# Pool's last round of expert blocks written out behind its loop, without token loads for blocks past the end

## The chip, the core and the metric

The kernel runs on one core of a Trainium2 chip. The metric is the device time of one execution in microseconds (us); lower is better. The kernel before was timed three times: 2335.83, 2337.03 and 2338.58 us, median 2337.03 us.

## What is computed

Two layers of a hybrid mixer over 256 latent tokens and 256 context tokens of width 1024. Each layer has a token mixer and then a mixture of experts: a router gives every token two of 16 experts, and the tokens of an expert are put into blocks. A layer's experts compute, cut to what matters here:

```python
flat_e = top_idx.reshape(-1)                  # two experts for each token
...
padded = (counts + MOE_BLOCK - 1) // MOE_BLOCK * MOE_BLOCK
...
def run_block(args):
    tok, e = args
    xb = h_pad[tok]
    return (jax.nn.silu(xb @ w1[e]) * (xb @ w3[e])) @ w2[e]
...
return jnp.zeros((N + 1, D), y.dtype).at[buf_tok].add(y)[:N]
```

How many blocks there are is known only when the router has run. In layer 0 the experts see 512 tokens, in layer 1 only the 256 latent tokens.

## The kernel before

The kernel is written engine by engine, with semaphores set by hand; the order of an engine's work is the order of its code. A block is 32 rows (BLK) with at least one block for each expert.

The stage "route" ends with VectorE (DVE) writing the running number of blocks by expert into expert_blocks (`blocks`, L1436 and L1437), with a scatter of the tokens into the HBM buffer `dispatched` (`xbuf`) by GpSimd (POOL, L1539), and with a meeting of TensorE (PE), ScalarE (ACT) and VectorE (`meet`, L303: each drains and adds to the semaphore `met`, then waits until it is complete; the drain is L301).

The stage "experts" goes block by block:

- PE (`expert_block`, L851) multiplies a block with w1 and w3 (L833), then with w2 (L842). The loops over blocks run inside a static loop over the 16 experts.
- ACT copies the tokens of the next block from one of four slots of token_blocks (`next_tokens`, L1117) and counts that in `x_cur`; behind its loop it drains and adds 4 (L1140).
- VectorE copies a finished block into one of four slots of output_blocks (L1468) and counts that in `y_sb`; behind its loop it drains and adds 4 (L1469).
- SyncE (SP) queues the weights of later experts as blocks are done (L512 to L523), and at the end brings back the tokens that it had put aside (L523).
- POOL moves tokens in and results out, four slots in turn: `slot_step` (L1561). A step for block b waits until ACT has copied block b, loads block b + 4 into the same slot (`load_x`, L1548, four DMAs of 32 KB from `dispatched` into token_blocks), passes the tokens of block b + 2 on to ACT once they have landed, waits for the result of block b, and stores it (`store_y`, L1553, four DMAs of 32 KB from output_blocks into the HBM buffer expert_out). Then it waits for an older store of the next slot and lets VectorE use that.

A round is four steps. The number of rounds is the number of blocks divided by four, rounded up (L1559). The first round is written out (L1578), the others are a loop (L1580). The steps of the last round load blocks 4 past themselves, which are all past the end, and the last round can have steps for blocks that do not exist: they store a slot of output_blocks into rows of expert_out that nobody reads. ACT's and VectorE's 4 extra counts let these steps run. Behind the loop POOL waits until every load and every store has landed (L1583 to L1585), does a one-element instruction (L1587), waits for the meeting, and gathers the results of each token by indirect DMA (L1591), two for each tile of 128 tokens. VectorE waits for these gathers, weights and adds them (L1477, L1478, L1484); PE turns the sums. Then comes layer 1, whose first weights SP queues when all gathers of layer 0 have landed (L450), or the final norm.

Of the kernel before, what the change touches and what calls it, by code (L numbers as in the profile page):

```python
# [19 lines left out]
P = 128  # L20
# [14 lines left out]
NE, NG, EPG = 16, 4, 4  # L35
FF = 1024
BLK = 32
MAXB = TOK * 2 // BLK + NE
SLOTS = 4
SPLIT = (1,)  # L40
PICKED = 2
# [4 lines left out]
I32 = mybir.dt.int32  # L46
ALU = mybir.AluOpType
# [27 lines left out]
def q_tiles(l):  # L75
    return 4 if l < DEPTH - 1 else 2
# [50 lines left out]
def build(nc, x, c, ctx, c_ctx, w_ada, b_ada, norm1_w, norm2_w, w_in, w_gk_up, b_gk, gla_norm_w, rpb,  # L127
# [5 lines left out]
    with ExitStack() as cm:  # L133
        def sb(name, shape, dt=F32):
            return cm.enter_context(nc.sbuf_tensor(name, shape, dt))

        def sem(name):
            return cm.enter_context(nc.semaphore(name))
# [90 lines left out]
        waited = sb("waited", [1, DEPTH])  # L229
        warm = sb("table_loads", [1, 8])  # L230
        slot = sb("choice_slots", [P, 4, 2], I32)
        blocks = sb("expert_blocks", [P, 2, NE], I32)

        ps = cm.enter_context(nc.psum_tensor("ps", [P, 8, 512], F32))

# [47 lines left out]
        x_landed = [[sem(f"x_landed_{l}_{s}") for s in range(SLOTS)] for l in range(DEPTH)]  # L283
        y_stored = [[sem(f"y_stored_{l}_{s}") for s in range(SLOTS)] for l in range(DEPTH)]
# [11 lines left out]
        def met_at(l, stage):  # L296

            return MODS_MET + 3 * (1 + len(STAGES) * l + STAGES.index(stage))

        def arrive(eng):  # L300
            eng.drain().then_inc(met, 1)  # L301

        def meet(eng, value):  # L303
            arrive(eng)
            eng.wait_ge(met, value)
# [847 lines left out]
        def _(dve):  # L1153
            own = [0]

            def link(ins):

                own[0] += 1
                ins.then_inc(chain["dve"], 1)
                dve.wait_ge(chain["dve"], own[0])  # L1160
# [112 lines left out]
            for l in range(DEPTH):  # L1273
                m, TQ, NQ = moe[l], q_tiles(l) * P, q_tiles(l)
# [38 lines left out]
                for h in range(GH):  # L1313
# [19 lines left out]
                    for i in range(7):  # L1333
                        for d in range(2):
                            dve.wait_ge(g_ds, 14 * n + 2 * i + d + 1)
                            b = ps[:, 2 * d + i % 2, 0:DV]
# [9 lines left out]
                    for i in range(gate_fill(l, h, 0)[1], gate_fill(l, h, 4)[1] + 1):  # L1346
                        b = G[:, i, h // 2 * 512:h // 2 * 512 + 512].rearrange("p (a e) -> p a e", a=2)
# [30 lines left out]
                def R(a, n, split=None):  # L1378
                    v = rt[:, a:a + n]
                    return v if split is None else v.rearrange("p (i e) -> p i e", e=split)  # L1380
# [48 lines left out]
                cnt, nbf, inc, base, pos = R(780, NE), R(796, NE), R(812, NE), R(828, NE), R(848, N, NE)  # L1429
# [19 lines left out]
                                                  over(R(912 + 4 * c_, NQ), PICKED * BLK), ALU.is_equal)  # L1449
                link(ins)  # L1450
                nc.vector.tensor_tensor(hot[:, 0, 0:NQ, :], hot[:, 0, 0:NQ, :], hot[:, 1, 0:NQ, :], ALU.add).then_inc(r_hot, 1)
                meet(dve, met_at(l, "route"))


# [2 lines left out]
                total = dve.value_load(blocks[0:1, 0, NE - 1:NE], min_val=1, max_val=MAXB)  # L1457
# [42 lines left out]
        @block.gpsimd  # L1500
        def _(pool):
            nc.gpsimd.memset(zero, 0.0).then_inc(chain["pool"], 1)
            pool.wait_ge(chain["pool"], 1)
            pool.dma_start(rp.rearrange("l h r w -> (l h r) w").rearrange("(a b) w -> a (b w)", b=2), zero[0:120, 0:2 * RPAD]).then_inc(s_rpz, 16)
            pool.wait_ge(s_rpz, 16)
            for l in range(DEPTH):
                pool.dma_start(rp[l, :, :, GRID_W - WIN_C:GRID_W + WIN_C - 1].rearrange("h r w -> (h r) w"),
                               rpb[l].rearrange("h r w -> (h r) w")).then_inc(s_rp, 16)
            pool.wait_ge(met, MODS_MET)
            pool.wait_ge(s_rp, 32)  # L1510

            def copy_bias(l):
                src = rp[l, :, WIN_R - GROWS:WIN_R + GROWS - 1, :].rearrange("h r w -> h (r w)").rearrange("(a h) n -> a h n", a=1)
                pool.dma_start(rx[l].rearrange("c h r w -> c h (r w)"), src.to_broadcast([GRID_W, NH, RW * RPAD])).then_inc(s_rx, 16)

            copy_bias(0)

            def zero_fill(buf, rows, done):

                with pool.Fori(0, rows // (2 * P)) as r:  # L1520
                    for a in range(2):
                        pool.dma_start(buf[bass.ds(r * (2 * P) + a * P, P), :], zero).then_inc(s_zfill, 16)
                    pool.wait_ge(s_zfill, 32 * r + (16 * done + 32))
                if rows % (2 * P):
                    pool.dma_start(buf[rows - P:rows, :], zero).then_inc(s_zfill, 16)
                    pool.wait_ge(s_zfill, 16 * (done + rows // P))

            zero_fill(xbuf, XROWS, 0)
            zero_fill(ybuf, YROWS, XROWS // P)
            pool.wait_ge(s_zfill, ZFILLS)  # L1530
            pool.wait_ge(s_rx, 16)
            copy_bias(1)
            for l in range(DEPTH):
                m, NQ = moe[l], q_tiles(l)
                pool.wait_ge(r_slot, l + 1)
                pool.wait_ge(r_natc, QT0[l] + NQ)
                for i in range(NQ):
                    for c_ in range(2):
                        pool.indirect_dma_start(xbuf, bass.IndirectOffsetOnAxis(slot[:, i, c_:c_ + 1], 0), h2ns[l][:, i, :], None,  # L1539
                                                ).then_inc(m["scattered"], 16)  # L1540
                pool.wait_ge(r_pickc, l + 1)
                pool.sem_inc(m["x_here"], PICKED)
                pool.wait_ge(met, met_at(l, "route"))
                pool.wait_ge(m["scattered"], 32 * NQ)

                def load_x(b, s):
                    for q in range(4):
                        pool.dma_start(xblk[32 * q:32 * q + 32, 256 * s:256 * s + 256],  # L1548
                                       xbuf[bass.ds(b * BLK, BLK), 256 * q:256 * q + 256]).then_inc(x_landed[l][s], 16)

                def store_y(b, s):
                    for q in range(4):
                        pool.dma_start(ybuf[bass.ds(b * BLK, BLK), 256 * q:256 * q + 256],  # L1553
                                       yblk[32 * q:32 * q + 32, 256 * s:256 * s + 256]).then_inc(y_stored[l][s], 16)

                for s in range(PICKED, SLOTS):
                    load_x(s, s)
                total = pool.value_load(blocks[0:1, 0, NE - 1:NE], min_val=1, max_val=MAXB)
                rounds = (total + (SLOTS - 1)) // SLOTS  # L1559

                def slot_step(r, s, first):  # L1561

                    b = SLOTS * r + s
                    pool.wait_ge(m["x_cur"], b + 1)
                    load_x(b + SLOTS, s)

                    pool.wait_ge(x_landed[l][(s + 2) % SLOTS], 64 * r + 64)
                    pool.sem_inc(m["x_here"], 1)

                    pool.wait_ge(m["y_sb"], b + 1 + AHEAD["y_sb"])  # L1570
                    store_y(b, s)

                    after, wrap = (s + 1) % SLOTS, (s + 1) // SLOTS
                    if wrap or not first:
                        pool.wait_ge(y_stored[l][after], 64 * r + 64 * wrap)
                    pool.sem_inc(m["y_room"], 1)

                for s in range(SLOTS):  # L1578
                    slot_step(0, s, True)
                with pool.Fori(1, rounds) as r:  # L1580
                    for s in range(SLOTS):
                        slot_step(r, s, False)
                for s in range(SLOTS):  # L1583
                    pool.wait_ge(x_landed[l][s], 64 * rounds + 64 * (s >= PICKED))
                    pool.wait_ge(y_stored[l][s], 64 * rounds)  # L1585

                nc.gpsimd.tensor_tensor(waited[:, l:l + 1], ones[0:1, 0:1], ones[0:1, 0:1], ALU.mult)  # L1587
                pool.wait_ge(met, met_at(l, "experts"))
                for i in range(NQ):
                    for c_ in range(2):  # L1590
                        pool.indirect_dma_start(yg[:, 2 * i + c_, :], None, ybuf, bass.IndirectOffsetOnAxis(slot[:, i, c_:c_ + 1], 0),  # L1591
                                                ).then_inc(s_gather[i], 16)
# [55 lines left out]
```

## Time and profile before

| what | value |
|---|---|
| three timed runs | 2335.83, 2337.03, 2338.58 us, median 2337.03 us |
| the profiled execution | 2330.97 us |
| its span, first to last instruction | 2329.4 us, mean granted TensorE clock 0.920 |
| PE matmuls busy | 1947.6 us, 84% |
| VectorE, ACT busy | 462.9 us, 20%; 526.3 us, 23% |
| POOL busy (DMA issues on it included) | 305.3 us, 13% |
| DMA queue of SP (weights) | 501.73 MB, 55.6% of 16 engines' span |
| DMA queue of POOL | 47.90 MB, 5.9% |
| token loads of POOL (L1548) | 272 DMAs of 32 KB |
| result stores of POOL (L1553) | 256 DMAs of 32 KB |
| VectorE instructions of one block (L1463) | 122, two a block: 61 blocks in both layers |

256 stores are 64 steps, 16 rounds; 61 of them are for real blocks. The profile is of one execution, which was 6 us shorter than the median of the timed runs, so differences are worked out inside that execution and then taken off the median. Times in the rows below are from the start of the span.

### The profile page before, as it was taken

The page shows a single profiled execution, that of the slowest core. Times are in us where ns is not written, and L with a number is a line of the kernel's source. Part 1 is how long each engine was busy: PE and PEld are TensorE (multiplying, and loading weights), DVE is VectorE, ACT ScalarE, POOL GpSimd, SP SyncE. Part 2 cuts the span into 40 slices and gives each one's busy share as a digit, 9 for nine tenths or more (in the row PEclk, how much of TensorE's full clock was granted, in tenths as well). Part 3 has the DMA queues.
Part 4 walks back from the last instruction along what each step waited for, and adds up shares of the span by engine and source line. Part 5 has one row for each costly group of instructions (what it writes and reads, how often), then busy time and mean ns, then how long its engine had stood idle before and what let it go on. Part 6 is the DMA issues. An engine that isn't in the chain of part 4 may idle for free.

```text
span 2329.4 us, 42315 instructions
## 1 busy us (share of the span) xinstructions
PE 1947.6 (84%) x17518; PEld 1059.3 (45%) x17518; DVE 462.9 (20%) x1186; ACT 526.3 (23%) x1070; POOL 305.3 (13%) x591
## 2 busy tenths in 40 slices
PE   5999999999996999997777499999997657845662
PEld 3444455544443555554443344455785323422331
DVE  3114333320024111110000512334213000000002
ACT  3053333300003222221111205334202111201111
POOL 0110000000001333332222100000000312211112
PEclk8999999999997999998898599999998879977885
DMA  9985211032345799899996856121576999999982
GB/s 325 344 294 190 88 65 37 23 133 79 126 180 214 292 408 404 334 407 409 409 408 255 224 181 214 39 73 37 199 301 240 387 412 406 407 413 416 416 329 68
DMA packets 163337, 593.31 MB, mean 255 GB/s; under 512 B 33404, under 2 KB 35892, under 8 KB 146580
## 3 DMA queue, kind: packets, MB, share of 16 engines
q1 hardware_dynamic: 117524, 501.73, 55.6%
q0 software_dynamic: 24896, 47.90, 5.9%
q10 hardware_dynamic: 20800, 41.94, 5.0%
q8 instruction: 95, 1.56, 0.3%
q14 instruction: 22, 0.18, 0.0%
HBM read 558.37 MB, written 36.85 MB: 256 GB/s over the span
## 4 chain that ended last, share of the span: by engine, by line
PE 62%; DMA 24%; SPq 6%; DVE 4%; issue 2%; ACT 1%; POOL 0%; DVEq 0%; POOLq 0%; ACTq 0%
DMA units<-in_w 21%; PE ps L550 20%; PE ps L553 14%; PE ps L833 9%; SPq L427 6%; PE ps L842 5%; PE ps L532 3%; PE ps L562 2%; PE ps L656 2%; DMA units<-in_w_ada 2%; PE ps L673 1%; PE ps L606 1%; PE ps L597 1%; PE ps L627 1%; PE ps L726 1%
## 5 line engine op out<-in xcount | busy, mean ns | idle before, releaser
L833 PE MATMUL ps<-units,expert_block 128*32 128x256 f32 x7808 | 483.3, 401 | 139.9 <-DMA units<-in_w 127.6
L550 PE MATMUL ps<-units 128*128 128x512 f32 (+1 forms) x1408 | 475.0, 499 | 13.7 <-ACT units L1007 8.2
L833 PEld LDWEIGHTS ps<-units,expert_block 128*32 128x32 f32 x7808 | 261.3, 115 | 334.3 <-issue 195.7
L553 PE MATMUL ps<-units 128*128 128x512 f32 x800 | 368.7, 600 | 0.0
L550 PEld LDWEIGHTS ps<-units 128*128 128x128 f32 x1408 | 268.6, 192 | 217.7 <-issue 191.8
L842 PE MATMUL ps<-units,expert_block 128*32 128x256 f32 x3904 | 260.8, 412 | 82.3 <-DMA units<-in_w 82.3
L1553 POOL DMA_DIRECT2D expert_out<-output_blocks x256 | 126.9, 496 | 699.8 <-DVE output_blocks L1468 659.9
L553 PEld LDWEIGHTS ps<-units 128*128 128x128 f32 x800 | 143.2, 190 | 159.7 <-issue 157.4
L842 PEld LDWEIGHTS ps<-units,expert_block 128*32 128x32 f32 x3904 | 124.5, 117 | 187.7 <-DMA units<-in_w 93.4
L1131 ACT ACTIVATE expert_block<-ps 128x128 f32<-128x128 f32 x122 | 33.9, 278 | 532.8 <-PE ps L833 532.8
L1539 POOL DMA_INDIRECT dispatched<-units,choice_slots x12 | 11.8, 982 | 1081.3 <-DVE choice_slots L1444 1078.3
L1463 DVE TENSOR_TENSOR expert_block<-expert_block,ps 128x128 f32<-128x128 f32 x122 | 35.1, 288 | 589.5 <-ACT expert_block L1131 589.5
L532 PE MATMUL ps<-constants,units 128*128 128x128 f32 x498 | 81.9, 308 | 75.3 <-DVE units L1478 54.0
L1548 POOL DMA_DIRECT2D token_blocks<-dispatched x272 | 135.0, 499 | 57.0 <-issue 29.1
L532 PEld LDWEIGHTS ps<-constants,units 128*128 128x128 f32 x498 | 66.1, 159 | 120.3 <-issue 92.8
L989 ACT ACT_TABLE_LOAD x68 | 87.2, 1283 | 4.8 <-issue 1.6
L945 ACT ACTIVATE units<-ps 128x512 f32<-128x512 f32 (+1 forms) x32 | 15.7, 491 | 246.8 <-PE ps L550 246.8
L1465 DVE COPY expert_block<-ps 128x256 f32<-128x256 f32 x61 | 25.9, 425 | 181.9 <-PE ps L532 181.9
L562 PE MATMUL ps<-units,silu_c 128*32 128x128 f32 x1536 | 50.9, 290 | 9.7 <-DMA units<-in_w_ada 8.8
L562 PEld LDWEIGHTS ps<-units,silu_c 128*32 128x32 f32 x1536 | 44.8, 117 | 26.4 <-issue 22.2
L1139 ACT ACTIVATE expert_block<-ps 128x128 f32<-128x128 f32 x61 | 16.9, 278 | 163.8 <-PE ps L532 163.8
L1468 DVE COPY output_blocks<-ps 128x256 f32 x61 | 25.9, 425 | 136.8 <-PE ps L842 136.8
(175 smaller groups left out, 1272.2 us busy)
## 6 DMA issues: line engine op xcount, KB each, us to landing
units<-in_w SPq DMA_DIRECT2D x132, 2048.0 KB, 25.9
units<-in_w SPq DMA_DIRECT2D x30, 4096.0 KB, 41.2
units<-in_w_in SPq DMA_DIRECT2D x26, 2048.0 KB, 9.2
units<-in_w_ada ACTq DMA_DIRECT2D x20, 2048.0 KB, 11.6
token_blocks<-dispatched POOLq DMA_DIRECT2D x272, 32.0 KB, 6.5
units<-in_w_ada SPq DMA_DIRECT2D x4, 2048.0 KB, 18.3
units<-in_w_bo_gla SPq DMA_DIRECT2D x4, 2048.0 KB, 8.5
units<-in_w_out SPq DMA_DIRECT2D x4, 2048.0 KB, 7.9
```

Of the source, the lines that this page charges most:

```text
L427: sp.dma_start(WG[e % 2][:, which, cols], (w1, w3)[which][l, e].rearrange("(p k) n -> p (k n)", k=KT)[:, cols]).then_inc(arrived(l, e, whi ...
L532: return nc.tensor.transpose(dst, src, ident[0:n, 0:n])
L550: mm = nc.tensor.matmul(ps[:, i, 0:N], w[:, k, i * P:(i + 1) * P], src[:, k, 0:N], start=(k == 0), stop=(k == kk - 1), skip_group_check=True)
L553: mm = nc.tensor.matmul(ps[:, BANK[cix, i], :], hTs[l][:, k, i * P:(i + 1) * P], w[:, k, :], start=(k == 0), stop=(k == kk - 1), skip_grou ...
L562: mm = nc.tensor.matmul(dst[32 * j:32 * j + 32, :], csil[:, k, :], w[:, k, j * P:(j + 1) * P], start=(k == 0), stop=(k == KT - 1), skip_gr ...
L656: nc.tensor.matmul(b, gt[t0:t0 + CH, d, 3, (cc // 2) * P:(cc // 2 + 1) * P], V[t0:t0 + CH, cc // 2, h * DV:(h + 1) * DV], start=True, stop ...
L833: mm = nc.tensor.matmul(ps[32 * q:32 * q + 32, 1 + half, 0:2 * P].rearrange("s (w n) -> s w n", w=2), xbT[:, k % 2, k // 2, :], WG[e % 2][ ...
L842: mm = nc.tensor.matmul(ps[32 * q:32 * q + 32, 4, 0:256], hbT[:, k % 2, k // 2, :], W2s[l][e % 2][:, c0:c0 + 256], start=(k == 0), stop=(k ...
L989: nc.scalar.activation(warm[:, j:j + 1], epst[0:1, :], function)
L1463: nc.vector.tensor_tensor(hblk[:, cols], silu_g[:, cols], ps[:, 1 + half, P:2 * P], ALU.mult).then_inc(m["h_sb"], 1)
L1548: pool.dma_start(xblk[32 * q:32 * q + 32, 256 * s:256 * s + 256], xbuf[bass.ds(b * BLK, BLK), 256 * q:256 * q + 256]).then_inc(x_landed[l] ...
L1553: pool.dma_start(ybuf[bass.ds(b * BLK, BLK), 256 * q:256 * q + 256], yblk[32 * q:32 * q + 32, 256 * s:256 * s + 256]).then_inc(y_stored[l] ...
```

## The change

POOL's last round is taken out of the loop and written behind it. Its steps leave out the wait for ACT and the token load; the third and fourth of them also leave out the wait for a landed load. The loop runs one round fewer. The final wait is for stores only. The number of the last round is made from the number of blocks less one, which VectorE writes into a third row of expert_blocks with one more instruction at the end of "route".

```diff
-        blocks = sb("expert_blocks", [P, 2, NE], I32)
+        blocks = sb("expert_blocks", [P, 3, NE], I32)
...
                 nc.vector.tensor_tensor(hot[:, 0, 0:NQ, :], hot[:, 0, 0:NQ, :], hot[:, 1, 0:NQ, :], ALU.add).then_inc(r_hot, 1)
+                nc.vector.tensor_scalar(blocks[:, 2, :], inc, -1.0, None, ALU.add)
                 meet(dve, met_at(l, "route"))
...
-                total = pool.value_load(blocks[0:1, 0, NE - 1:NE], min_val=1, max_val=MAXB)
-                rounds = (total + (SLOTS - 1)) // SLOTS
-
-                def slot_step(r, s, first):
+                before_last = pool.value_load(blocks[0:1, 2, NE - 1:NE], min_val=NE - 1, max_val=MAXB - 1)
+                final = before_last // SLOTS
+
+                def slot_step(r, s, first=False, last=False):
 
                     b = SLOTS * r + s
-                    pool.wait_ge(m["x_cur"], b + 1)
-                    load_x(b + SLOTS, s)
-
-                    pool.wait_ge(x_landed[l][(s + 2) % SLOTS], 64 * r + 64)
+                    if not last:
+                        pool.wait_ge(m["x_cur"], b + 1)
+                        load_x(b + SLOTS, s)
+                    if not last or s + 2 < SLOTS:
+                        pool.wait_ge(x_landed[l][(s + 2) % SLOTS], 64 * r + 64)
                     pool.sem_inc(m["x_here"], 1)
...
                 for s in range(SLOTS):
-                    slot_step(0, s, True)
-                with pool.Fori(1, rounds) as r:
+                    slot_step(0, s, first=True)
+                with pool.Fori(1, final) as r:
                     for s in range(SLOTS):
-                        slot_step(r, s, False)
+                        slot_step(r, s)
                 for s in range(SLOTS):
-                    pool.wait_ge(x_landed[l][s], 64 * rounds + 64 * (s >= PICKED))
-                    pool.wait_ge(y_stored[l][s], 64 * rounds)
+                    slot_step(final, s, last=True)
+                for s in range(SLOTS):
+                    pool.wait_ge(y_stored[l][s], 64 * final + 64)
```

What it does to the order of instructions is seen at two places. The first is POOL in layer 0, between the store of a round's third step and that of its fourth. Before, this is in the loop for every round, the last one too (an ISA row is the register arithmetic for the next DMA's address; the names in brackets are semaphores that are waited for):

```order
L1553 ISA
L1553 DMA expert_out<-output_blocks 32x256
L1548 ISA [waits y_stored_0_3,x_cur_0]
L1548 DMA token_blocks<-dispatched 32x256
L1548 ISA
L1548 DMA token_blocks<-dispatched 32x256
L1548 ISA
L1548 DMA token_blocks<-dispatched 32x256
L1548 ISA
L1548 DMA token_blocks<-dispatched 32x256
L1553 ISA [waits x_landed_0_1,y_sb_0]
L1553 DMA expert_out<-output_blocks 32x256
```

With the change the last round stands behind the loop's branch, and the same place of it reads:

```order
L1554 ISA
L1554 DMA expert_out<-output_blocks 32x256
L1572 REGISTER_ALU [waits y_stored_0_3]
L1554 ISA [waits y_sb_0]
L1554 DMA expert_out<-output_blocks 32x256
L1554 ISA
L1554 DMA expert_out<-output_blocks 32x256
L1554 ISA
L1554 DMA expert_out<-output_blocks 32x256
L1554 ISA
L1554 DMA expert_out<-output_blocks 32x256
L1590 ISA [waits y_stored_0_0]
```

Four token loads with their arithmetic are gone between two stores, and one register instruction stands there; a store still has its arithmetic ahead of each DMA, as in the loop.

The second place is VectorE at the end of "route" in layer 0. With the change it reads as follows; L1452 is new, and the row behind it is the first one after the meeting:

```order
L1443 TENSOR_REDUCE token_blocks<-token_blocks 128x4 [waits own_steps_dve]
L1444 CAST choice_slots<-token_blocks 128x4 [waits own_steps_dve]
L1447 TENSOR_TENSOR output_blocks<-constants,token_blocks 128x256 x2
L1451 TENSOR_TENSOR output_blocks<-output_blocks 128x256 [waits own_steps_dve]
L1452 TENSOR_SCALAR expert_blocks<-token_blocks 128x16
L1457 COPY expert_block<-ps 128x256 [waits xT_ps_0,compute_engines_met]
```

Nothing else moves on VectorE, and nothing on PE, ACT and SP.

## Rows read from the trace of the kernel before

**Rows 1.** The page: the span, and the chain that ended last, by engine.
```profile
span 2329.4 us, 42315 instructions
...
PE 62%; DMA 24%; SPq 6%; DVE 4%; issue 2%; ACT 1%; POOL 0%; DVEq 0%; POOLq 0%; ACTq 0%
```

**Rows 2.** Chain of waits, end of layer 0's experts: start us, us, what.
```profile
1214.12 41.63 DMA units<-in_w
...
1271.56 2.34 PE ps L842 x40
...
1283.71 1.73 DMA expert_out<-output_blocks
...
1290.24 5.96 DMA units<-expert_out,choice_slots
```

**Rows 3.** Timeline of POOL there: start, us, operation, count [idle before <-releaser].
```profile
1233.97 2.26 POOL L1548 DMA_DIRECT2D token_blocks<-dispatched  x4 [0.72 <-issue]
...
1244.87 2.26 POOL L1548 DMA_DIRECT2D token_blocks<-dispatched  x4 [0.25 <-issue]
...
1275.29 2.27 POOL L1553 DMA_DIRECT2D expert_out<-output_blocks  x4 [6.58 <-DVEq L1469]
1277.81 1.69 POOL L1548 DMA_DIRECT2D token_blocks<-dispatched  x3 [0.25 <-issue]
1279.67 0.50 POOL L1548 DMA_DIRECT2D token_blocks<-dispatched  x1 [0.18 <-issue]
1280.41 0.50 POOL L1553 DMA_DIRECT2D expert_out<-output_blocks  x1 [0.24 <-issue]
1282.53 1.67 POOL L1553 DMA_DIRECT2D expert_out<-output_blocks  x3 [1.62 <-issue]
1285.61 0.18 POOL L1587 TENSOR_TENSOR waited<-constants 1x1 f32<-1x1 f32 x1 [1.40 <-DMA expert_out<-output_blocks]
```

**Rows 4.** Timeline of POOL, end of layer 1's experts.
```profile
2240.65 2.27 POOL L1548 DMA_DIRECT2D token_blocks<-dispatched  x4 [0.71 <-issue]
...
2279.83 2.27 POOL L1553 DMA_DIRECT2D expert_out<-output_blocks  x4 [6.52 <-DVEq L1469]
2282.35 2.26 POOL L1548 DMA_DIRECT2D token_blocks<-dispatched  x4 [0.25 <-issue]
2284.86 2.27 POOL L1553 DMA_DIRECT2D expert_out<-output_blocks  x4 [0.24 <-issue]
...
2293.54 0.18 POOL L1587 TENSOR_TENSOR waited<-constants 1x1 f32<-1x1 f32 x1 [1.39 <-DMA expert_out<-output_blocks]
```

**Rows 5.** Chain of waits, ahead of the last two blocks of layer 1.
```profile
2219.63 41.54 DMA units<-in_w
```

**Rows 6.** Timeline of POOL in layer 0, the pause before the one in rows 3.
```profile
1173.40 1.67 POOL L1548 DMA_DIRECT2D token_blocks<-dispatched  x3 [1.62 <-issue]
```

**Rows 7.** Stretches 1214:1256 and 2219:2261: us, engines' busy (x), PEclk, DMA share, GB/s.
```profile
1214.00:1256.00 42.00, 29.68 (x479) 16.36 (x473) 3.43 (x10) 7.10 (x18) 9.44 (x19) 0.94 1.02 411
...
2219.00:2261.00 42.00, 24.03 (x293) 12.33 (x293) 2.00 (x6) 4.13 (x11) 4.10 (x9) 0.80 0.98 392
```

**Rows 8.** Timeline of all engines at the end of "route" in layer 0.
```profile
743.03 0.17 DVE L1436 CAST expert_blocks<-token_blocks 128x16 int32<-128x16 f32 x1
743.12 0.17 DVE L1437 CAST expert_blocks<-token_blocks 128x16 int32<-128x16 f32 x1
...
747.02 6.28 PE L890 MATMUL ps<-units,output_blocks 128*32 128x256 f32 x64 [5.08 <-DVEq L301]
```

**Rows 9.** DMA issues of 1274 to 1287, with the median us to landing.
```profile
expert_out<-output_blocks POOLq DMA_DIRECT2D x8, 32.0 KB, 1.7
```

**Rows 10.** Lines L1553 and then L1548 over the whole span: us to landing.
```profile
DMA to landing us min/median/max: 1.7/5.6/9.4
...
DMA to landing us min/median/max: 1.8/6.5/12.9
```

**Rows 11.** The page: one of the two queues that bring instructions.
```profile
q14 instruction: 22, 0.18, 0.0%
```

## The prediction, made before the changed kernel had run

> **What bounds the kernel now.** I read the page's chain first: it gives PE 62% and DMA 24% of the span, and POOL itself nothing that rounds to 1% [rows 1]. On that alone a change to POOL's queue would be worth nothing. But the share is an average over stages, and "issue", 2% of the chain, is time that stands between one instruction of an engine and its next. So I followed the chain in order of time at the end of layer 0's experts [rows 2]: a weight load ends at 1255.79, PE runs the last blocks until 1273.90, and the next pieces of any length are the landing of a result store (1283.71 to 1285.44) and the landing of a gather (1290.24 to 1296.20). Between 1274 and 1290 PE, ACT and VectorE have nothing to do; the chain runs through POOL.
>
> POOL's timeline says what it does there [rows 3]. The store of the last real block starts at 1275.29. Then come four token loads (1277.81 and 1279.67), a store (1280.41 and 1282.53), a wait for that store's landing, and the one-element instruction at 1285.61, from which the gathers go out. Layer 0 ran 40 steps for 39 blocks, so the loads at 1277.81 fetch tokens for nobody, and so does the store behind them. Layer 1 ran 24 steps for 22 blocks: after the last real store at 2279.83 the pattern of loads and store comes twice, until 2293.54 [rows 4]. In both layers the gathers, the combine and everything later wait for the end of this queue.
>
> **What the change removes.** 32 loads leave, 16 in each layer: those of the steps for blocks 36 to 39 in layer 0 and 20 to 23 in layer 1. Only those behind the last real store lie on the path by their issue.
>
> - Layer 0, one group. From the end of the last real store (1275.29 + 2.27 = 1277.56) to the first DMA of the next store (1280.41) are 2.85 us, of which 0.24 is the store's own arithmetic and stays: 2.61 us go [rows 3].
> - Layer 1, two groups, each 0.25 + 2.26 = 2.51 us [rows 4]: 5.02 us go.
> - The pause in the last store of layer 0. Its second DMA comes 1.62 us after its first has ended [rows 3]; within a group of 2.27 us with four DMAs of 0.50 the usual gap is 0.09, so 1.53 us are extra. The pause before it lies at 1173.40, after the first load of a group [rows 6]. From there to the next I counted POOL's DMAs: 3 loads, a store of 4, six steps of 8, 4 loads and 1 of the store, 60. With the change the same count reaches 3 + 4 + 3 x 8 + 4 x 4 = 47 by the end of the last store. If the pause comes by count, it is not in that store any more: 1.53 us go. If it comes for another reason, none go. I take 1.53, as two pauses at equal counts, and 0 is the other bound.
> - Bandwidth. The loads at 1233.97 and 1244.87 [rows 3] and at 2240.65 [rows 4] run while the last weights stream in, and the chain waits for those weights [rows 2, 5] with the 16 DMA engines at a share of 1.02 and 0.98 [rows 7]. Four loads are 131 KB: 0.32 us at 411 GB/s, twice, and 0.33 us at 392 GB/s, 0.97 us together. The other bound is 0, if the weights are held by something else than bytes. I take 0.97, as the share leaves no room for extra bytes.
> - The other removed loads (1266.45, 2270.99 and so on) lie where POOL waits for VectorE, 6.58 and 6.52 us ahead of the last real stores [rows 3, 4]: nothing. The waits for ACT and for landed loads had long been fulfilled: nothing.
>
> **What it adds.** VectorE's new instruction is one more of 128x16 at the end of "route", where PE waits for VectorE's drain (5.08 us [rows 8]). Two such instructions without a wait between them start 0.09 us apart [rows 8]; twice that is +0.18 us (bounds 0.09 and the full duration of 0.17 each). POOL's load of the block number reads another row of the same tile, and its division is simpler: nothing. The last round's steps are new code for steps that ran in the loop before. The order shows one arithmetic row ahead of each DMA, as in the loop, so I keep 2.27 us for a store; the written-out first round shows no such row and is the reason for a lower bound, worked out below.
>
> **What is late next.** Where the load was, the next store follows; its landing (1.73 us [rows 2], median 1.7 in this stretch [rows 9]) stays as the last wait. The gathers wait besides for the meeting, which PE, ACT and VectorE have reached once the last block is copied, before the last real store starts. So the gathers come earlier by the whole sum, and the next layer or the final norm with them.
>
> **The sum.** 2.61 + 5.02 + 1.53 + 0.97 - 0.18 = 9.95 us. Against the profiled execution's own 2330.97 us that gives 2321.0. That execution was 6 us shorter than the median of the three timed runs; no term depends on what made it so, and so I take the same sum off the median: 2337.03 - 9.95 = 2327.1 us.
>
> **A rule against the row.** A POOL load takes 0.50 us of POOL's time, and the next one does not start before: the chain runs from one to the next. The Trainium skill, "DMA: Bandwidth & Descriptors", section "Anatomy of one DMA — SWDGE (gpsimd) path", puts a DMA's fixed 2 us almost wholly on the write's receipt, and gives dispatch some 50 ns and descriptor generation a small, variable time. By that, twelve loads on the path would be worth an estimated 0.6 us and not 7.6. The row is the nearer witness, as it is this very place, and the sum goes by it.
>
> **The rivals.**
>
> *Only issue goes (0.18).* The pause comes at another of the last stores, and the weights do not arrive earlier. Then 2.61 + 5.02 - 0.18 = 7.45 us go: 2329.6 us. For it: one pair of pauses is thin evidence for a count. Against it: rows 7, where there is no free DMA share.
>
> *The half microsecond is a wait (0.13).* If POOL does not work for 0.50 us on each load but is held until the queue behind it has room, or if the landing of the real stores ends the stage anyway, taking the loads away leaves the stage's end where it is, and only bandwidth is gained: 0.97 - 0.18 = 0.79 us, 2336.2 us. For it: over the whole span a store takes 5.6 us to land in the median and 9.4 at most [rows 10], which from 1277.56 would reach as far as 1287. Against it: in this stretch the median is 1.7 us [rows 9], so the queue is empty, and 0.50 us is what each of these DMAs takes in rows 3 and in rows 4 alike. The rule above would have it this way. I put into this case as well that the change fails to do what it says; the loop's bounds speak against that, as they run rounds 1 to 8 and 1 to 4, and the last round follows as number 9 and 5.
>
> *New code has to be brought in (0.05).* The last round is now code that POOL runs once, behind a branch, while in the loop it ran code that it had just run. If its instructions were not there when the last stores are due, POOL would stand still for a transfer in each layer. The trace has no such stop on POOL; a small transfer in it takes between 1.8 and 12.9 us to land [rows 10]. With 12.9 us in both layers: 25.8 - 9.95 = 15.9 us lost, 2352.9 us. It turns the sign from 5.0 us in each layer on, and makes a slower kernel beyond 0.2% from 7.3 us. For it: this is the only thing that gets longer. Against it: the last round begins more than 40 us before its end and waits for VectorE between stores [rows 3, 4], so a stop has to fall behind the last real store, where all DMA engines are nearly idle; the queue named q14 brought instructions 22 times in the whole program [rows 11], far too seldom for anything that a loop's pass or exit would cause each time. The Trainium skill, "Runtime: NRT & Kernel Launch", section "Instruction fetch mechanics", says that code is fetched ahead in sequence and that a taken branch out of the fetched window costs a fetch; by it the written-out round is the safe form and a loop whose body comes to lie across a page's edge is the danger, and rows 11 agree that loops here do not fetch at each pass.
>
> **The numbers.** The forecast's own case has 0.64. Its time and the first rival's lie on the same side, so faster by more than 0.2% (4.7 us, about what a measurement of this kernel can tell from no change) has 0.64 + 0.18 = 0.82; the second rival is within 0.2%: 0.13; the third is slower: 0.05. For the range: the first rival gives 2329.6, with the new VectorE instruction at its full duration 2329.8; at the other end, if the last round's stores go as fast as 4 x 0.50 = 2.00 instead of 2.27 us, five stores on the path (two in layer 0, three in layer 1) are worth up to 1.4 us more: 2325.7. The three timed runs lie 2.75 us apart, and half of that goes on at either end, which gives 2324.3 to 2331.2. I widen it to 2324.0 to 2332.0; the second and the third rival, 0.18 together, are left out.
>
> **What would show it.** On POOL's timeline of the changed kernel: 240 token loads instead of 272; in layer 0 one group of stores right behind the last real store and no load between, in layer 1 two; from the start of the last real store to the one-element instruction about 10.32 - 2.61 - 1.53 = 6.2 us instead of 10.3 in layer 0, and 13.71 - 5.02 = 8.7 instead of 13.7 in layer 1; the next pause of 1.6 us not inside the last stores of layer 0; the weights' last wait ending 0.6 and 0.3 us earlier against the start of the stage; PE behind "route" starting 0.09 us later against VectorE's last large instruction. The forecast is wrong if the stores stand apart by as much as before, if the landing of the last store grows by what the loads gave, if POOL stands still behind the last real store without a wait for a semaphore, or if the gathers start earlier and the combine does not.

## The result and the profile after

The changed kernel takes 2319.68 us (median of four runs, 2319.30 to 2320.16); the kernel before takes 2336.43 us in the same comparison (four runs, 2333.82 to 2338.58; three of them are the runs that the prediction had). The ratio is 0.9942, with a 95% interval of 0.9923 to 0.9961. So it is faster, as forecast, but by 16.75 us between the medians where 9.95 were forecast, and its time lies below the range of 2324 to 2332. The profiled execution took 2319.31 us.

The first view of the profile after is from the page: the span, one of the queues that bring instructions (packets, MB, share), and the chain that ended last, by engine.

```profile
span 2317.7 us, 42211 instructions
...
q14 instruction: 23, 0.19, 0.0%
...
PE 61%; DMA 25%; SPq 6%; DVE 4%; issue 2%; ACT 2%; POOL 1%; DVEq 0%; POOLq 0%; ACTq 0%
```

The chain by engine reads as it did in [rows 1], though 11.7 us of the span are gone: shares of the whole do not show such a change. POOL's timeline at the ends of layer 0's and layer 1's experts does (start, us, line, operation, count, [idle before <-releaser]):

```profile
1259.35 2.25 POOL L1554 DMA_DIRECT2D expert_out<-output_blocks  x4 [16.92 <-DVE output_blocks L1469]
1270.70 2.25 POOL L1554 DMA_DIRECT2D expert_out<-output_blocks  x4 [9.10 <-DVEq L1470]
1273.30 2.25 POOL L1554 DMA_DIRECT2D expert_out<-output_blocks  x4 [0.35 <-issue]
1276.95 0.18 POOL L1590 TENSOR_TENSOR waited<-constants 1x1 f32<-1x1 f32 x1 [1.41 <-DMA expert_out<-output_blocks]
...
2273.24 2.25 POOL L1554 DMA_DIRECT2D expert_out<-output_blocks  x4 [9.14 <-DVEq L1470]
2275.84 2.25 POOL L1554 DMA_DIRECT2D expert_out<-output_blocks  x4 [0.36 <-issue]
2278.44 2.25 POOL L1554 DMA_DIRECT2D expert_out<-output_blocks  x4 [0.36 <-issue]
2282.07 0.18 POOL L1590 TENSOR_TENSOR waited<-constants 1x1 f32<-1x1 f32 x1 [1.39 <-DMA expert_out<-output_blocks]
```

Behind the last real store (1270.70 and 2273.24) stand one and two stores of blocks past the end and no load. From the start of the last real store to the one-element instruction, called the **tail** from here on, are 6.25 us in layer 0 and 8.83 in layer 1. Before they were 10.32 and 13.71 [rows 3, 4]. So 4.07 and 4.88 us left, and the landing (1.41 and 1.39 us) did not grow to take their place.

The chain in order of time has the last waits for weights of both layers (start, us, what), to be read beside 41.63 and 41.54 [rows 2, 5]:

```profile
1212.04 39.99 DMA units<-in_w
...
2213.64 40.91 DMA units<-in_w
```

They fell by 1.64 and 0.63 us; the second is less than the scatter of that wait in the kernels below. The token loads, grouped by their line (count; ns min/median/max), are 240, as they had to be:

```profile
L1549 POOL DMA_DIRECT2D token_blocks<-dispatched x240: 496/498/577, 764.9 to 2212.6; - x120
```

The timeline at the end of "route" has VectorE's added instruction (L1452):

```profile
744.64 0.42 DVE L1451 TENSOR_TENSOR output_blocks<-output_blocks 128x256 f32<-128x256 f32 x1
744.98 0.17 DVE L1452 TENSOR_SCALAR expert_blocks<-token_blocks 128x16 int32<-128x16 f32 x1
...
746.10 4.02 PE L890 MATMUL ps<-units,output_blocks 128*32 128x256 f32 x33 [5.14 <-DVEq L301]
```

PE starts 1.46 us after the start of L1451. In the kernel before that was 1.40 us (745.62, from the same view, to the 747.02 of [rows 8]), so the instruction costs 0.06 us in a layer.

### The profile page after: what moved, and what is told of

Its sections match the earlier page's. It is cut to its first block, busy times and chain, and to the rows that moved or that the text cites. A ratio compares the mean times of both kernels' runs of the same rounds, so it can differ in the third digit from the quotient of the medians.

```text
span 2317.7 us, 42211 instructions
## 1 busy us (share of the span) xinstructions
PE 1945.8 (84%) x17518; PEld 1056.2 (46%) x17518; DVE 463.0 (20%) x1188; ACT 526.4 (23%) x1070; POOL 290.3 (13%) x559
## 3 DMA queue, kind: packets, MB, share of 16 engines
q8 instruction: 95, 1.56, 0.3%
## 4 chain that ended last, share of the span: by engine, by line
PE 61%; DMA 25%; SPq 6%; DVE 4%; issue 2%; ACT 2%; POOL 1%; DVEq 0%; POOLq 0%; ACTq 0%
DMA units<-in_w 21%; PE ps L550 20%; PE ps L553 14%; PE ps L833 9%; SPq L427 6%; PE ps L842 5%; PE ps L532 3%; DMA units<-in_w_ada 2%; PE ps L562 2%; PE ps L656 2%; PE ps L673 1%; PE ps L606 1%; PE ps L597 1%; PE ps L627 1%; PE ps L726 1%
## 5 line engine op out<-in xcount | busy, mean ns | idle before, releaser
L1549 POOL DMA_DIRECT2D token_blocks<-dispatched x240 | 119.4, 500 | 51.2 <-issue 25.2
L562 PE MATMUL ps<-units,silu_c 128*32 128x128 f32 x1536 | 50.8, 289 | 12.3 <-DMA units<-in_w_ada 10.7
```

Source lines behind the costliest of these rows:

```text
L562: mm = nc.tensor.matmul(dst[32 * j:32 * j + 32, :], csil[:, k, :], w[:, k, j * P:(j + 1) * P], start=(k == 0), stop=(k == KT - 1), skip_gr ...
```

## The experiments

Three later comparisons stand behind this, each on another chip and each with runs of the kernel before beside it. This table holds what was read from every kernel: the medians of time in us (number of runs), the tails, and the last wait for weights of each layer (L0 and L1 are the layers). A time of one run is not read as a verdict; such a kernel was run for its trace.

| kernel | time | before, same comparison | tail L0 | tail L1 | weights L0 | weights L1 |
|---|---|---|---|---|---|---|
| before (profiled) | 2330.97 | | 10.32 | 13.71 | 41.63 | 41.54 |
| after (profiled) | 2319.31 | | 6.25 | 8.83 | 39.99 | 40.91 |
| again | 2319.79 (6 runs) | 2330.46 (26) | 6.25 | 8.84 | 40.07 | 40.28 |
| written_out_with_loads | 2330.53 (12) | 2330.46 | 10.20 | 14.05 | 41.50 | 41.56 |
| no_loads_steps_3_4 | 2321.07 (9) | 2330.46 | 6.17 | 8.74 | 41.54 | 41.38 |
| no_loads_steps_1_2 | 2328.42 (12) | 2330.46 | 8.76 | 13.83 | 40.11 | 41.34 |
| one_load_of_four | 2321.62 (1) | 2331.72 (9) | 6.89 | 10.16 | 40.10 | 40.35 |
| load_step_1_only | 2319.92 (1) | 2331.72 | 6.22 | 8.77 | 40.86 | 41.18 |
| load_step_2_only | 2323.33 (1) | 2331.72 | 6.16 | 8.80 | 40.80 | 41.08 |
| no_steps_past_end | 2321.11 (5) | 2331.72 | 5.84 | 8.66 | 40.23 | 41.26 |
| short_pieces_steps_1_2 | 2313.51 (1) | 2332.66 (11) | 6.17 | 8.74 | 40.23 | 40.67 |
| again_beside_branches | 2322.28 (6) | 2332.66 | 6.24 | 8.83 | 40.09 | 40.56 |
| steps_branched_around | 2312.44 (6) | 2332.66 | 3.74 | 3.86 | 40.07 | 40.75 |

**The same kernel again.** No edit.

> The changed kernel once more, unchanged, for the size of the gain. From the two profiles, the two tails on POOL (from the start of the last real store to the one-element instruction) gave 4.07 and 4.88 us, 8.95 together, while the medians of the timed runs lie 16.75 us apart. Theory 1 (the tails and up to 1 us of bandwidth are all that the change gives; the rest is that the runs of the kernel before scatter): 9 to 11 us faster than the kernel before when both run on the same chip, 0.9955 to 0.996, and runs of the kernel before that lie several us apart. Theory 2 (the change gives some 7 us more somewhere else): 16 to 17 us again, 0.993, and a difference between the profiles that stands in a stage other than the two tails.

Measured: 2319.79 us (2313.41 to 2322.74), ratio 0.9943 [0.9924, 0.9962]. The changed kernel takes what it took; the kernel before takes 2330.46 us here (2326.42 to 2338.68) and not 2336.43. The difference is 10.67 us.

**The last round written out, with all its loads.** This and the next kernels take the change and keep the loads of the steps in STILL, which counts the steps from 0:

```
+                STILL = (0, 1, 2, 3)
...
-                    if not last:
+                    if not last or s in STILL:
                         pool.wait_ge(m["x_cur"], b + 1)
                         load_x(b + SLOTS, s)
-                    if not last or s + 2 < SLOTS:
+                    if not last or s + 2 < SLOTS or s - 2 in STILL:
...
+                    if s in STILL:
+                        pool.wait_ge(x_landed[l][s], 64 * final + 64 + 64 * (s >= PICKED))
```

> The last round written out behind the loop as in the change, with the new VectorE instruction, but with all its token loads, the waits ahead of them and the final waits for them. Theory 1: the loads are the gain, so this one is like the kernel before, 0 to 0.2 us slower, with tails of about 10.3 us in layer 0 and 13.7 us in layer 1 and a pause of 1.6 us inside the last store of layer 0. Theory 2a (the straight code behind the loop is itself worth something, by what it spares in branches or by where the code lies): 5 to 7 us faster than the kernel before. Theory 3 (new code has to be brought in): longer tails than before, each by over 1 us.

Measured: ratio 0.9999 [0.9988, 1.0009]. POOL's timeline at the end of layer 0:

```profile
1273.36 2.27 POOL L1554 DMA_DIRECT2D expert_out<-output_blocks  x4 [6.57 <-DVEq L1470]
1275.87 2.26 POOL L1549 DMA_DIRECT2D token_blocks<-dispatched  x4 [0.24 <-issue]
1278.38 0.50 POOL L1554 DMA_DIRECT2D expert_out<-output_blocks  x1 [0.24 <-issue]
1280.50 1.67 POOL L1554 DMA_DIRECT2D expert_out<-output_blocks  x3 [1.62 <-issue]
1283.56 0.18 POOL L1594 TENSOR_TENSOR waited<-constants 1x1 f32<-1x1 f32 x1 [1.40 <-DMA expert_out<-output_blocks]
```

The pattern of [rows 3] is back in code that is no longer a loop, the pause of 1.62 us at the same DMA included. (In layer 1 one gap of 0.45 us, whose cause the trace does not name, makes its tail 0.3 us longer.) Within 0.1% the form of the code is worth nothing either way; what gains is the loads that are left out.

**Half of the loads each.** STILL = (0, 1), so the loads of steps 3 and 4 alone are left out; then STILL = (2, 3), so those of steps 1 and 2.

> The last round written out; its first two steps keep their token loads (blocks 36 and 37, 20 and 21), its last two steps go without (38 and 39, 22 and 23). The loads that run beside the weights are there, those between the last stores are not. Theory 1: tails as in the change, about 6.2 and 8.8 us, since 8 fewer DMAs are enough to take the pause out of the last store by count (52 of 60); 9.0 us faster than the kernel before, and at most 1.0 us slower than the change. Theory 4 (the bandwidth of the loads beside the weights is worth much more than 1 us): only some 9 us of the change's gain is left where the change gives 16.

> The last round written out; its first two steps go without token loads, its last two steps keep theirs. Between the last stores nothing changes but the count of DMAs. Theory 1: the tail of layer 0 is 10.3 - 1.5 = 8.8 us if the pause comes by count (then it is at 60 and the queue has only 52 by the end of the last store), 10.3 if it comes for another reason; the tail of layer 1 stays 13.7; the bandwidth gives up to 0.97 us; together 0.8 to 2.3 us faster than the kernel before. Theory 4: 5 us or more faster.

Measured: 0.9965 [0.9950, 0.9979] and 0.9986 [0.9973, 1.0000]; the medians lie 9.39 and 2.04 us under the kernel before, and the second interval reaches 1. POOL's timeline of the second, at the end of layer 0:

```profile
1272.27 2.28 POOL L1554 DMA_DIRECT2D expert_out<-output_blocks  x4 [6.65 <-DVEq L1470]
1274.79 2.26 POOL L1549 DMA_DIRECT2D token_blocks<-dispatched  x4 [0.24 <-issue]
1277.36 2.28 POOL L1554 DMA_DIRECT2D expert_out<-output_blocks  x4 [0.31 <-issue]
1281.03 0.18 POOL L1594 TENSOR_TENSOR waited<-constants 1x1 f32<-1x1 f32 x1 [1.40 <-DMA expert_out<-output_blocks]
```

The loads stand between the stores as ever, yet the pause has gone: eight DMAs fewer come before it. Both halves drop it, so their gains overlap by its 1.56 us (10.32 - 8.76): 9.39 + 2.04 - 1.56 = 9.87 us, beside the 10.67 of both at once. The chain of the first kernel, at layer 0's last wait for weights:

```profile
1213.61 41.54 DMA units<-in_w
```

With the loads of both first steps the weights take as long as before; with neither, 40.0 to 40.2 us, in seven kernels of the table.

**One load of four in steps 3 and 4.**

```
+                def load_x(b, s, parts=4):
+                    for q in range(parts):
...
+                    elif s >= 2:
+                        pool.wait_ge(m["x_cur"], b + 1)
+                        load_x(b + SLOTS, s, 1)
...
+                    if s >= 2:
+                        pool.wait_ge(x_landed[l][s], 64 * final + 64 + 16)
```

> The change, but the third and fourth step of the last round keep one of their four loads of 32 KB. If each load on POOL's way costs its issue, the tail of layer 0 is 6.25 + 0.6 = 6.9 us and that of layer 1 is 8.85 + 2 x 0.6 = 10.1 us. If POOL's time at the loads were a wait for the queue to empty, one load would cost either nothing (6.3 and 8.9) or as much as four (8.8 and 13.8).

POOL's timeline at the end of layer 0:

```profile
1273.45 2.25 POOL L1554 DMA_DIRECT2D expert_out<-output_blocks  x4 [8.36 <-DVEq L1470]
1275.94 0.50 POOL L1549 DMA_DIRECT2D token_blocks<-dispatched  x1 [0.24 <-issue]
1276.70 2.25 POOL L1554 DMA_DIRECT2D expert_out<-output_blocks  x4 [0.27 <-issue]
1280.34 0.18 POOL L1595 TENSOR_TENSOR waited<-constants 1x1 f32<-1x1 f32 x1 [1.39 <-DMA expert_out<-output_blocks]
```

One load in layer 0 adds 0.64 us to the tail (6.89 - 6.25), and two in layer 1 add 1.33 (10.16 - 8.83). The price is paid for each load, while the landing stays at 1.39 us: it is time in POOL's queue that no landing covers. Whether POOL works in it or is held for as long at each DMA, these rows do not tell. By the Trainium skill, "DMA: Bandwidth & Descriptors", section "Anatomy of one DMA — SWDGE (gpsimd) path", the sequencer's dispatch takes some 50 ns and descriptor generation a small, variable time. This row does not bear out that the two are small together: each such DMA holds POOL for 0.50 us and costs some 0.65 us on the path.

**The loads of step 1 alone, and of step 2 alone.** STILL = (0,) and STILL = (1,), one run each.

> The last round written out, with the token loads of its first step alone. The last wait for weights in layer 0 was 41.5, 41.5 and 41.6 us in the three kernels with the loads of both first steps, and 40.0, 40.1 and 40.1 us in the three without. If the two groups cost alike, 40.8 us; if only the one that stands closer to the end of the weights counts, 40.05 us; if this one alone counts, 41.5 us. By bytes alone a group would be worth 0.32 us (40.4).

> The last round written out, with the token loads of its second step alone. If the two groups cost alike, the last wait for weights in layer 0 is 40.8 us; if only this group, the closer one to the end of the weights, counts, 41.5 us; if it does not count, 40.05 us. In layer 1 these loads come after the weights: there the wait is as in the change.

Layer 0's wait for weights takes 40.86 and 40.80 us. Beside 40.09 us, the mean of the seven kernels with neither, each group of four loads adds 0.7 to 0.8 us, and the two together 1.5. So the prices add up, and a group costs 0.75 us and not the 0.32 that its bytes would take at 411 GB/s [rows 7].

**Short pieces in steps 1 and 2.** STILL = (0, 1), and the loads of the last round bring 16 columns in place of 256:

```
+                def load_x(b, s, n=256):
...
-                    for q in range(4):
-                        pool.dma_start(xblk[32 * q:32 * q + 32, 256 * s:256 * s + 256],
-                                       xbuf[bass.ds(b * BLK, BLK), 256 * q:256 * q + 256]).then_inc(x_landed[l][s], 16)
+                    for q in range(4):
+                        pool.dma_start(xblk[32 * q:32 * q + 32, 256 * s:256 * s + n],
+                                       xbuf[bass.ds(b * BLK, BLK), 256 * q:256 * q + n]).then_inc(x_landed[l][s], 16)
...
+                        load_x(b + SLOTS, s, 16 if last else 256)
```

> The loads of the last round's first two steps stand as in the kernel before, those of the other two are gone; but each of the eight takes 16 columns in place of 256, so the same number of pieces with a sixteenth of their bytes (what they bring is never read). L0's last wait for weights was 41.5 us with these loads whole and 40.1 us without them. If they delay the weights by their bytes: 40.1 to 40.3 us. If by the number of their pieces: 41.3 to 41.6 us.

The chain of this kernel at layer 0's last weights:

```profile
1212.49 40.23 DMA units<-in_w
```

Eight loads with all their pieces and a sixteenth of their bytes cost 0.14 us beside the mean of no loads, no more than the highest of those seven kernels (40.23), where the whole ones cost 1.5. POOL's queue in that stretch (packets, MB, share) shows that the number of pieces did not fall: it has 768 packets, as many as in the kernel before, where the changed kernel has 512. The first two lines are of the changed kernel from 1212 to 1252, the last is of this one from 1212 to 1254:

```profile
DMA packets 2832, 16.77 MB, mean 419 GB/s; under 512 B 352, under 2 KB 352, under 8 KB 2251
q0 software_dynamic: 512, 0.53, 3.8%
...
q0 software_dynamic: 768, 0.54, 4.1%
```

So the delay goes with bytes, as the prediction had it, but at 0.75 us for 131 KB: in that time 411 GB/s would bring 308 KB. The traces show where the rest is. Over the first 39.5 us of this wait the DMA engines move 409 to 410 GB/s in the three kernels with both groups, 413 and 415 with one, and 418 to 420 in the seven with neither (417 with the short pieces). The whole loads do not only take their share, they go with a lower rate of all DMA together; why it falls is open.

**Leaving out the steps past the end, two attempts.** The first put each of the last three steps into a loop meant to have no pass or one:

```
+                left = before_last % SLOTS
+                slot_step(final, 0, last=True)
+                for s in range(1, SLOTS):
+                    with pool.Fori(0, (left + (SLOTS - s)) // SLOTS):
+                        slot_step(final, s, last=True)
...
+                    pool.wait_ge(y_stored[l][s], 64 * final + (64 if s == 0 else 64 * ((left + (SLOTS - s)) // SLOTS)))
```

> The change, and besides the second, third and fourth step of the last round each in a loop of 0 or 1 passes, so that a step for a block past the end is left out whole, its store too. What is left out is never read. If the end of each layer's experts is POOL's own issue, one group of stores goes in layer 0 and two in layer 1: from the last real store to the one-element instruction about 3.7 us in both layers (6.25 less 2.60, 8.85 less 5.20), at most 0.3 us more for the branches, and 7.2 to 7.8 us less than the change in all, 17.5 to 18.5 us less than the kernel before, about 0.992. If the landing of the real stores or the meeting ends the stage, the tails stay above 5 us and less than 4 us is gained on the change.

POOL's timeline at the end of layer 0:

```profile
1276.11 2.24 POOL L1554 DMA_DIRECT2D expert_out<-output_blocks  x4 [9.10 <-DVEq L1470]
1279.01 2.24 POOL L1554 DMA_DIRECT2D expert_out<-output_blocks  x4 [0.65 <-issue]
1281.95 0.18 POOL L1595 TENSOR_TENSOR waited<-constants 1x1 f32<-1x1 f32 x1 [0.69 <-DMA expert_out<-output_blocks]
```

The store past the end is still there, and the whole program has all its 256 stores: a loop whose bounds are equal ran its body once. (The wait behind it is of 0.69 us only, as it was written not to count that store.) The edit did not do what was meant, and the gain of 10.61 us (0.9948 [0.9934, 0.9962]) is that of the change. What it does show is the loop's price: the stores stand 0.65 us apart in place of 0.35. The second attempt takes a branch on the same expression in place of the loop:

```
-                    with pool.Fori(0, (left + (SLOTS - s)) // SLOTS):
+                    with pool.If((left + (SLOTS - s)) // SLOTS):
```

> Each of the last three steps of the last round stands behind a branch that is taken where its block is past the end, so its store, too, is left out: two steps and eight stores in layer 0, and by the block count one to three in layer 1. The stores left out are of blocks that no token reads. Theory (each DMA of POOL's between the last real store and the one-element instruction costs its 0.6 us, 2.6 us with the 0.35 us of a step): L0's tail falls from 6.25 us in the changed kernel to about 3.5 us with one phantom store gone, plus 0.3 us for each branch, L1's from 8.83 us to about 3.8 us with two gone, and the time falls by about 7 us under the changed kernel's beside it, 0.991 of the kernel before. Rival (stores behind the last real one are hidden beside its landing): tails within 0.6 us of 6.25 and 8.83 us, no gain beside the changed kernel.

> The changed kernel as it is, for the medians beside it. Theory (the sum of the terms, some 10 to 11 us, off whatever the kernel before takes on the same chip): ratio 0.9943 to 0.9960, tails 6.25 us in L0 and 8.8 us in L1. Rival (the absolute time that the prediction named, 2327.1 us): 2324 to 2332 us whatever the kernel before takes.

POOL's timeline of the second attempt, at both ends:

```profile
1272.03 2.24 POOL L1554 DMA_DIRECT2D expert_out<-output_blocks  x4 [9.09 <-DVEq L1470]
1275.77 0.18 POOL L1595 TENSOR_TENSOR waited<-constants 1x1 f32<-1x1 f32 x1 [1.50 <-DMA expert_out<-output_blocks]
...
2271.35 2.26 POOL L1554 DMA_DIRECT2D expert_out<-output_blocks  x4 [9.14 <-DVEq L1470]
2275.21 0.18 POOL L1595 TENSOR_TENSOR waited<-constants 1x1 f32<-1x1 f32 x1 [1.60 <-DMA expert_out<-output_blocks]
```

The wait now follows the last real store, and 244 stores are left, 12 fewer for three steps. The tails fall by 2.51 and 4.97 us, 7.48 together, and the medians by 9.84 (2312.44 beside 2322.28 for the change in the same comparison). The other 2.4 us are not accounted for; the six runs of either kernel lie 6 to 7 us apart. Against the kernel before it is 0.9917 [0.9899, 0.9935], where the change as it is has 0.9957 [0.9941, 0.9974]. This version beats both kernels. The rival, stores hidden beside a landing, falls. So does the other one: the changed kernel's 2322.28 us lies outside 2324 to 2332 and is 10.38 under the kernel before.

## Why the prediction missed

**The step that failed** is the one after the sum: "no term depends on what made it so, and so I take the same sum off the median". That the terms do not depend on it is right. That the three runs' median, 2337.03 us, is this kernel's level is not. The first comparison does not show it, as its kernel before took 2336.43; the later three do. In them the kernel before ran 46 times, with medians of 2330.46, 2331.72 and 2332.66 us and single runs from 2326.42 to 2338.68. Only 6 of the 46 reach the lowest of the three runs shown, 2335.83. The same 9.95 us off the kernel before of the same comparison give 2330.46 - 9.95 = 2320.5 and 2332.66 - 9.95 = 2322.7, beside the 2319.79 and 2322.28 that the change took there: as a difference the forecast held. The profiled execution's own 2330.97 us was the better base: 2330.97 - 9.95 = 2321.0, which is 1.3 us from the result. That it was so close is in part luck, as it too is one run of a kernel that scatters. The range had the same fault: it took the noise from the three runs' own 2.75 us, where 12 us was the spread.

The miss adds up so: the time came 7.4 us under the forecast (2327.1 - 2319.68), of which 6.06 are the base (2337.03 - 2330.97) and the rest, 1.36, the terms below and scatter.

**Issue and pause, 9.16 us (2.61 + 5.02 + 1.53): held.** The tails gave 4.07 + 4.88 = 8.95 us. The missing 0.21 is mostly the gap between stores, 0.35 us where the sum kept 0.24, three times.

**The pause by count: held.** It goes with 16 loads less and with 8 less in either half, stays with none less, and is never found at a later instruction of layer 0. The rival "Only issue goes" falls with it.

**Bandwidth, 0.97 us: the mechanism held, the size did not.** This term of the sum was too small by half. A group costs 0.75 us in layer 0, where the sum had 0.32: it counted the bytes of the loads alone, and the rate of all DMA falls with them as well. In layer 1 only the group of step 1 lies ahead of the end of the weights. The nine kernels without it (that with short pieces and that with step 2 alone among them) have 40.28 to 41.34 us and a mean of 40.8, the four with it 41.18 to 41.56 and a mean of 41.4, so some 0.6 us; the two overlap, and that price is weak. In all it is 1.5 + 0.6 = 2.1 us in place of 0.97.

**VectorE's instruction, 0.18 us:** 0.06 us twice, 0.12.

With these the sum is 8.95 + 2.1 - 0.12 = 10.9 us. The medians of the two comparisons that ran the change again differ by 10.67 and 10.38.

**"The half microsecond is a wait": refuted** in what it forecast, that taking loads away gives nothing: in one_load_of_four each load costs its 0.65 us and the landing gives nothing back. **"New code has to be brought in": refuted** by written_out_with_loads at 0.9999; q14 brought instructions 23 times in place of 22, and no stop of POOL shows in the tails of the changed kernel.

What stays open is why the first comparison has 16.75 us and the others 10.4 to 10.7. Its interval, 0.9923 to 0.9961, holds them (0.9954 would be 10.7 us of 2336.43). But of the 46 later runs only 11 reach 2333.82 us, the lowest of those four, so four in a row are hardly chance, and nothing was tried that tells what they had in common.

## What to carry to other kernels

At the end of a stage, count what each queue still issues for nobody: where the last real result has left and another engine waits for the end of the queue, every small DMA that is issued from there on costs its issue in full, stores as much as loads (here some 0.65 us each). A term that is worth 0.4% is forecast as a difference; three runs that agree within 3 us do not fix the base that it is taken from, and a profiled execution that stands 6 us off them is a warning to widen the range down to it. To leave work out, branch around it, and look in the trace whether it has gone.

## What the runs showed of the hardware

- POOL pauses for 1.6 us after every 60 of its DMAs in a layer's experts: behind numbers 125, 185, 245, 305 and 365 of the kernel before, counted along its timeline. The one at 365 [rows 3] is gone wherever 8 or more DMAs fewer come ahead of it. In layer 1 the two pauses are 60 DMAs apart as well, and lie at the same places of the program whatever layer 0 left out, so the count does not simply run on. The cause is open.
- Token loads that ran beside the full weight stream of layer 0 delayed it by 0.75 us for 131 KB, by bytes and not by pieces (that it is not the pieces rests on one run). With eight of them all DMA together moved 409 to 410 GB/s, with none 418 to 420.
- The same kernel's runs lie up to 12 us apart on one chip, at a mean granted clock between 0.916 and 0.922 that goes only weakly with the time (a correlation of -0.34 over 26 runs).
- A loop of POOL's with equal bounds ran its body once, and cost 0.3 us more between two stores.
